# The heads' sums of squares in a two-block transformer kernel: squares transposed by TensorE and summed from PSUM by VectorE

**Profiler page.** The page is one execution under the profiler, slowest core; times in us unless marked ns, Lnnn a source line. Parts: engine busy times, 40 slices in busy tenths (PEclk is TensorE's granted clock), DMA queues, the critical chain, the costliest instruction groups (busy, mean ns, idle before and its releaser), DMA issues.

```text
span 950.0 us, 12330 instructions; the slowest of 8 cores (936.5 to 950.0 us)
## 1 busy us (share of the span) xinstructions
PE 930.6 (98%) x4714; PEld 789.2 (83%) x4714; DVE 650.0 (68%) x914; ACT 485.8 (51%) x793; POOL 231.5 (24%) x199
## 2 busy tenths in 40 slices
PE   8999999999998999999989999999999999999998
PEld 7999888878886888888868887889887788788886
DVE  5514257383469999999967577747556647988885
ACT  6301112212137999999982353246227545876773
POOL 0302422334312666666440004004022200000000
PEclk8788877899999999999999999999999999988887
DMA  8400101011300000000016521022017437999950
GB/s 262 139 23 23 44 23 45 23 45 44 116 20 1 1 1 2 1 2 1 1 38 229 177 89 50 28 89 67 23 50 227 158 98 245 334 338 323 348 193 23
DMA packets 28714, 93.65 MB, mean 99 GB/s; under 512 B 3248, under 2 KB 6064, under 8 KB 28656
## 3 DMA queue, kind: packets, MB, share of 16 engines
q1 hardware_dynamic: 27008, 89.28, 28.8%
q10 hardware_dynamic: 1648, 3.59, 1.2%
HBM read 92.33 MB, written 0.52 MB: 98 GB/s over the span
## 4 chain that ended last, share of the span: by engine, by line
PE 80%; DVE 9%; ACT 6%; issue 2%; DMA 2%; POOL 1%; ACTq 0%; SPq 0%; DVEq 0%; POOLq 0%
PE psb L467 12%; PE psa L467 11%; PE psb L1720 9%; PE psa L1720 7%; PE psd L1243 6%; PE psc L1212 4%; PE psd L1720 4%; PE psa L1893 2%; PE psb L1893 2%; PE psa L2205 1%; PE psd L2224 1%; ACT pb L1273 1%; PE psb L728 1%; DVE tiny L1361 1%; DVE ptl L1384 1%
## 5 line engine op out<-in xcount | busy, mean ns | idle before, releaser
L1701 DVE TENSOR_TENSOR ul<-uraw,uh 128x1024 fp32r<-128x1024 f32 (+1 forms) x97 | 114.8, 1227 | 24.7 <-ACT uh L1695 24.6
L1695 ACT ACTIVATE uh<-uraw 128x1024 fp32r<-128x1024 f32 (+1 forms) x109 | 107.1, 1035 | 5.7 <-DMA uraw<-blocks 5.6
L1384 DVE TENSOR_TENSOR ptl<-psc,pth 128x512 fp32r<-128x512 f32 x128 | 82.0, 683 | 5.9 <-ACT pth L1287 5.7
L1701 POOL TENSOR_TENSOR ul<-uraw,uh 128x1024 fp32r<-128x1024 f32 (+1 forms) x12 | 31.2, 2608 | 195.5 <-ACT uh L1695 195.5
L1287 ACT ACTIVATE pth<-psc 128x512 fp32r<-128x512 f32 x128 | 69.7, 595 | 13.7 <-PE psc L1212 13.1
L486 POOL TENSOR_TENSOR wh<-wraw,one 128x1024 fp32r<-128x1024 f32 x16 | 30.5, 1909 | 183.7 <-PE psa L467 52.5
L1212 PE MATMUL psc<-sqc,pb 128*128 128x128 f32 x512 | 68.1, 275 | 2.6 <-DVE ptl L1384 2.5
L1212 PEld LDWEIGHTS psc<-sqc,pb 128*128 128x128 f32 x512 | 57.4, 140 | 9.6 <-ACT pth L1287 2.8
L1243 PE MATMUL psd<-pth,vs 128*128 128x512 f32 x128 | 51.7, 404 | 2.3 <-ACT ot L1339 1.3
L1243 PE MATMUL psd<-ptl,vs 128*128 128x512 f32 x128 | 50.3, 393 | 0.0
L489 POOL TENSOR_TENSOR wl<-wraw,wh 128x1024 fp32r<-128x1024 f32 x16 | 40.0, 2502 | 1.3
(11 more groups left out here) (681 smaller groups left out, 2556.5 us busy)
## 6 DMA issues: line engine op xcount, KB each, us to landing
uraw<-blocks SPq DMA_DIRECT2D x102, 512.0 KB, 14.3
wraw<-slabs SPq DMA_DIRECT2D x34, 512.0 KB, 3.6
x<-xT SPq DMA_DIRECT2D x8, 520.0 KB, 11.6
h<-xT SPq DMA_DIRECT2D x8, 512.0 KB, 9.9
uraw<-blocks SPq DMA_DIRECT2D x7, 384.0 KB, 3.1
rmask<-rmask ACTq DMA_DIRECT2D x4, 512.0 KB, 6.0
uraw<-blocks SPq DMA_DIRECT2D x4, 288.0 KB, 2.6
ct<-dft SPq DMA_DIRECT2D x1, 780.0 KB, 6.2
```

Of the source, the lines that this page charges most:

```text
L1384: e.tensor_tensor(PTL[g % 2][:, 4 * h:4 * h + 4, v * P:v * P + P], PS[C][:, h, :].rearrange("p (k q) -> p k q", q=P), PTH[g % 2][:, 4 * h: ...
L1695: e.activation(uh(u)[:, 0:w], URAW[raw_place(u)][:, 0:w], ACT.Copy).then_inc(*acted.up(("unit high", u)))
L1701: e.tensor_tensor(ul(u)[:, 0:w], URAW[raw_place(u)][:, 0:w], uh(u)[:, 0:w], SUB).then_inc(*done.up(("unit low", u)))
```

**Timings so far.**

- time, median of 3 runs (lowest, highest): 953.66 us (952.37, 1030.7)
- the profiled execution's own time: 951.87 us
- its span on the slowest core: 950.0 us
- spans of the 8 cores: 936.5 to 950.0 us
- PE busy: 930.6 us (98%)
- DVE busy: 650.0 us (68%)
- ACT busy: 485.8 us (51%)
- POOL busy: 231.5 us (24%)
- chain that ended last: PE 80%, DVE 9%, ACT 6%

**Task.**

```python
def rmsnorm(x, g):
    xf = x.astype(jnp.float32)
    y = xf * lax.rsqrt(jnp.mean(xf * xf, axis=-1, keepdims=True) + EPS)
    return (y * g.astype(jnp.float32)).astype(x.dtype)

def attention_branch(q, k, v, q_g, k_g, cos, sin, n_tok):
    ...
    q = apply_rope(rmsnorm(q, q_g), cos, sin)      # q: 8 heads, k: 2 heads, 64 each
    k = apply_rope(rmsnorm(k, k_g), cos, sin)
    ...

def first_block(x, meta_tokens, norm_g, w_in, ...):
    h = jnp.concatenate([meta, x], axis=1)
    for i in range(DEPTH):
        u = rmsnorm(h, norm_g[i])
        proj = jnp.einsum('bld,de->ble', u, w_in[i])
        f_in, f_gate, q, k, v, a_gate = jnp.split(proj, SPLIT_POINTS, axis=-1)
        ...
```

**Modification.** The sums of squares are no longer products with columns of ones. TensorE transposes the squares into the two PSUM banks of the pair (for the keys, the 16 meta tokens into a bank of pair D), and VectorE sums each run of 64 from PSUM with one reduction; the mean is then computed in place from its output. The keys' spread, which stood behind the second query's projection, now stands within it, ahead of the fifth of its eight blocks. The sums of the first query wait for the finished keys ("heads", 0), as those of the second already did.

```diff
-        def token_sums(e, pair, tile, rhs, w, name, meta=False, bank=0, first=True, last=True):
-
-            n = 9 if meta else 8
-            for c in range(n):
-                rows = P if c < 8 else META
-                t = e.matmul(PS[pair][0:rows, bank, c * w:c * w + w], lhsT=tile[:, c * P:c * P + rows], rhs=rhs,
-                             start=first and c == 0, stop=last, skip_group_check=True)
-            t.then_inc(*psum.up(name))
-
@@ def pe_head_sums(e, j):
             e.wait_ge(*acted.on(("head sq", j)))
-            if j >= 2:
-                e.wait_ge(*vec.on(("heads", 0) if j == 2 else ("head mean", j - 2)))
-            token_sums(e, norm_pair[j], sqt, SQC[:, 2, 0:P:HD], 2, ("head sums", j), meta=j == 0, bank=j % 2)
+            if j >= 1:
+                e.wait_ge(*vec.on(("heads", 0) if j <= 2 else ("head mean", j - 2)))
+            for c in range(8):
+                t = e.transpose(PS[norm_pair[j]][:, c // 4, (c % 4) * P:(c % 4) * P + P], sqt[:, c * P:c * P + P],
+                                SQC[:, 0, :])
+            if j == 0:
+                t = e.transpose(PS[Dp][0:META, 1, 0:P], sqt[:, T:L], SQC[:, 0, :])
+            t.then_inc(*psum.up(("head sums", j)))
@@ def dve_head_rstd(e, j):
             two = (lambda x: x.rearrange("p (c w) -> p c w", w=2))
-            t = e.scalar_tensor_tensor(out=two(mean_squares(j)), in0=two(PS[pair][:, j % 2, 0:16]), scalar=1.0 / HD,
+            t = e.tensor_reduce(mean_squares(j), both(pair).rearrange("p (h n) -> p h n", n=HD), AX.X, ADD)
+            if j == 0:
+                t = e.tensor_reduce(TOK[0:META, 16:18], PS[Dp][0:META, 1, 0:P].rearrange("p (h n) -> p h n", n=HD),
+                                    AX.X, ADD)
+            t.then_inc(*vec.up(("head squares", j)))
+            e.wait_ge(*vec.on(("head squares", j)))
+            t = e.scalar_tensor_tensor(out=two(mean_squares(j)), in0=two(mean_squares(j)), scalar=1.0 / HD,
                                        in1=EX[:, 0:8].unsqueeze(2).to_broadcast([P, 8, 2]), op0=MUL, op1=ADD)
             if j == 0:
-                t = e.scalar_tensor_tensor(out=TOK[0:META, 16:18], in0=PS[pair][0:META, 0, 16:18], scalar=1.0 / HD,
+                t = e.scalar_tensor_tensor(out=TOK[0:META, 16:18], in0=TOK[0:META, 16:18], scalar=1.0 / HD,
                                            in1=EX[0:META, 8:9].to_broadcast([META, 2]), op0=MUL, op1=ADD)
@@ def pe_heads(e):
-                project(e, S_IN1 + 5 + j, full, xh, xl, halves((A, B)[(j - 1) % 2]), ("head", j))
-                if j == 2:
-                    pe_key_spread(e)
+                project(e, S_IN1 + 5 + j, full, xh, xl, halves((A, B)[(j - 1) % 2]), ("head", j),
+                        between={4: lambda: pe_key_spread(e)} if j == 2 else None)
                 pe_head_sums(e, j - 1)
```

**Predicted.** TensorE was taken to bound the head stage: 5.0 us gained less a 1.0 us wait, net 4.0, with about 0.9 lost if the clock rose at its old time; from near 952.6 to 949.0 us, range 945.0 to 953.0.

**Outcome.** Run time went down by 0.68%.

| | before | after |
|---|---|---|
| median of 5 runs (lowest, highest) | 953.51 us (952.37, 1030.7) | 947.49 us (946.76, 979.63) |
| profiled execution: span of the slowest core | 950.0 us | 944.9 us |
| PE busy | 930.6 us | 926.3 us |
| DVE busy | 650.0 us | 659.6 us |

The ratio is 0.9932, 95% interval 0.9916 to 0.9948: 0.7% faster. Runs in which some cores were disturbed, among them the highest of each kernel, are left out of the ratios.

The account below looks back on a forecast made before the run.

Parts of the forecast that it names:

- TensorE's own time: Head stage: 10.4 us of products with columns of ones replaced by 5.4 us of transposes, TensorE gaining 5.0 us.
- The wait on the keys' product: Head stage, first query's sums: keys' product ends at 123.4, second projection at 122.4, so TensorE is held about 1.0 us.
- VectorE's reductions: Head stage: five reductions of 128x1024 from PSUM, 1.2 us each; four fall into idle time, the first delays the keys' chain.
- The projections: Head stage: second projection counted at 12.82 us plus 1.2 for the spread inside; granted clock 0.75 in one stretch.
- The rise of the clock at its old time: Behind the heads: if the clock rises to 1.00 when it did before, 4 us of work moved ahead lose about 0.9 us.
- The gain carried to the end: Whole kernel: net 4.0 us from the head stage, less about 0.9, expected as a gain of 3 to 4 us.
- GpSimd's splits beside VectorE's turning: Rival at the first query's sums: keys' product later, a further 6 us of wait, ending near 955; no separate chance given.

**Why the forecast time held, and which steps did not.**

The measured 947.49 us (953.51 before; forecast 949.0 from a base of 952.6, range 945.0 to 953.0) lies in the range, but not by the forecast's sum. The gain has two causes of about equal size: TensorE's own time in the five groups of products that summed the squares, and clock won back in the projections behind these groups. On the traced core, the slowest one, they gave 3.55 and 4.06 us, 7.61 in all, in the stage of the head projections. Some 3.6 us of the lead were lost again later. That an unforeseen gain and an unforeseen loss nearly cancelled is luck.

**TensorE's own time: right.** The forecast took 10.4 us of products away and put 5.4 us of transposes in. The transposes took 1.20 us for the keys and 1.05 for a query without a wait (1.25 for the first query, behind the wait), 5.6 in all. With the wait and the moved spread counted, the stage gained 3.55 us outside its projections; 4.0 were forecast.

**The wait on the keys' product: right in size, partly by luck.** TensorE's transposes for the first query wait until VectorE has finished the keys: 1.0 us was forecast, 1.3 measured. Two errors cancelled in it. The mean of the keys' squares, 0.18 us before, took 1.86 us; and the first step of the query's turning took 1.29 us in place of 2.68. VectorE's row in the changed kernel:

```profile
108.68 1.86 DVE L806 SCALAR_TENSOR_TENSOR tok<-tok 128x16 f32<-128x16 f32 x1
...
113.47 1.29 DVE L785 SCALAR_TENSOR_TENSOR q<-tmp,cols,cos 128x1024 f32<-128x1024 f32 x1 [2.23 <-ACT tmp L740]
```

and GpSimd's, after:

```profile
108.14 2.38 POOL L489 TENSOR_TENSOR wl<-wraw,wh 128x1024 fp32r<-128x1024 f32 x1
```

The mean (L806) ends at 110.54 us and GpSimd's subtraction at 110.52. In the kernel before the mean read PSUM, and took 0.18 us at 109.33 us, while the same subtraction ran from 109.26 to 111.64. With the keys' spread put back behind the projection, a later mean that read SBUF while GpSimd was idle took 0.17 us. The Trainium skill (SBUF — State Buffer, "SBUF: two separate sides") says that a VectorE instruction with two SBUF inputs and a GpSimd instruction that reads SBUF exclude one another for a whole instruction; with that the trace agrees, 1.86 against 0.18 us.

The turning's first step (L785) stands beside GpSimd's product of the values in the kernel before (111.60 to 114.01 us) and behind it in the changed kernel (it ends at 112.90). Not every core had this luck: on two cores of the same execution at 0.81 the meta tokens' mean took 2.43 us in place of 0.14, beside GpSimd's product of the values. There TensorE waited 1.4 us for the spread and 2.0 us for the keys, and the next projection took 13.92 us in place of 12.61.

**VectorE's reductions: right.** 1.21 to 1.23 us each, four of the five behind idle time of VectorE, and TensorE waited for none but the first.

**The projections: the step that failed.** The forecast held their lengths fixed and priced only the groups. A granted clock of 0.75 in one stretch of the heads was read as a level of the stretch, though projections of the same 48 products took 14.04 and 12.73 us. The difference was a cost of the groups: behind three of the five, TensorE stood at 0.50 (1.2 GHz) in windows of 3.3 to 3.4 us. Without them the four projections took 50.44 in place of 54.50 us, 4.06 us less. That the columns moved are the cause, and not the time or the number of products, was shown by changing them in the kernel before: with 64 columns in place of 2, and as many products, the groups still took 2.07 to 2.3 us, no projection behind them more than 12.82 us, and the kernel 949.06 against 951.94 us. With the groups done twice over, the projections behind them took 13.7 us or more with 2 columns (all 24 on six cores) and 12.7 to 12.8 with 64 (31 of 32), and the kernel 968.75 and 958.8 us. The Trainium skill (TensorE: Matmul & The Clock Gate, "What's actually happening") has the half-speed clock as the default that activity releases. The level agrees, 0.50 of 2.4 GHz; but a row of TensorE that is 100% busy did not keep the clock here, as the windows at 0.50 show.

**The rise of the clock at its old time: right, its price too high.** The rise came at about 182.4 us, 183 before; five microseconds of the third gate projection then ran at 0.81 that before ran at 1.00. The forecast took 0.9 us for it; the lead fell from 8.73 us, at the end of the second gate projection, to 8.55 behind the last one, 0.2 us.

**The gain carried to the end: missed.** The forecast carried the gain of the stage to the end, less the 0.9 us. The lead of 8.55 us behind the gates (1.1 us of it was there before the first changed instruction, and is not the change's) was 4.97 at the end. 1.0 us went between 255 and 585 us, where the first products behind the attention stand at 0.50 in one window and ran at 1.00 before. 2.6 us went from there to the end, 2.2 of them behind 803.59 us (796.46 in the changed kernel), where the clock went to 0.81 some 25 us earlier than before. That the change caused these two was not shown; only that the time was lost there. Cores without the late stretch at 0.81 show the stage's gain whole: of those that ran the heads at 0.81, two of the changed kernel, with the wait of 1.3 us, took 929.6 and 929.9 us, and two of the kernel before 936.5 and 939.3, 6.6 to 9.7 us more. So 4.0 forecast and 6.0 measured hide a gain of 7.6 in the stage.

**What the forecast could not price: the state of the clock.** All of this holds where the head stage runs at 0.81. At 1.00 the projection ends earlier and VectorE's keys' chain does not: the wait is 4.5 us in place of 1.3, on three of the four cores traced at 1.00, and is followed by a half-clock stretch of its own. The rival that the forecast named, GpSimd's splits beside VectorE's turning, came true on such cores: the turning's last step took 2.80 us in place of 1.23 beside GpSimd's split of the next weights. It cost 1.6 us and not the 6 it was given; the shorter projection added 1.4. In later runs, where some cores ran the stage at 1.00, the changed kernel took 952.82 against 951.94 us, no difference. Its one traced execution there was its fastest, and the kernel before was not traced there, so the cause of that stays open. On the two cores that waited 4.5 us in that trace the clock then stood at 0.81 from 124 us on; in the first profile of the changed kernel a core that waited as long stayed at 1.00, so the wait alone does not bring it.

**What to carry to other kernels.**

Price a small group on TensorE by the work behind it too: compare equal projections ahead of and behind it, and if those behind are longer, look at the granted clock there. Sums by products with a column of ones load 128 columns of weights to move one or two; the same products with 64 columns took about the same time here (2.07 us against 2.01 a group), and the projections behind them ran at 0.81 without the fall to 0.50. This gain was seen where the stage runs at 0.81: at 1.00 the projections behind single groups took 11.2 us with 2 columns and with 64. When TensorE gets faster, or runs at a higher clock, see which chain on another engine does not follow, for that becomes the wait; and see whether GpSimd's work, which then starts earlier, falls beside it.

**What the runs showed of the hardware that was not expected.**

- A TensorE that is busy without a gap can lose its clock. At 0.81, groups of 16 records that move 2 columns each, 2.0 us long, were followed by some 3.3 us at 0.50, behind two to four of five groups on every core; with 64 columns, behind none on the two cores seen. At 1.00 the same groups, 1.7 us long, were followed by no slower projection; done twice over, 3.5 us, they were, by 12.8 us in place of 11.2.
- A small VectorE instruction can last as long as the GpSimd instruction beside it, here of 2.4 us: a mean of 128x16 with both inputs in SBUF took 1.86 us, and one of 16x2 2.43, where such means took 0.17 and 0.14 us otherwise.
- The clock of 0.81 is held by some cores and not by others of the same program: in one execution cores 0 and 1 ran the head stage at 1.00 and cores 2 to 7 at 0.81. The Trainium skill (TensorE: Matmul & The Clock Gate, "Seeing it yourself") tells of a limiter that takes a whole die to 13/16 and holds while the load lasts. The level agrees with the 0.81 of the rows; here it ended near 183 us on the traced core of the changed kernel with TensorE busy all the while (1.00 from 182.5 us), and two cores of a die were without it.
